# Even layer's order, vector tables padded to 16 rows, the last norm's root taken at the end, x turned first, four places for the neighbourhood bias

**Trace summary.** How to read it: one execution, slowest core, us unless ns; L and a number is a source line. 1 busy time by engine, 2 the same in 40 slices (tenths; PEclk the granted TensorE clock), 3 DMA queues, 4 the chain that set the end, 5 groups by cost and what they waited for, 6 DMA issues and landing times.

```text
span 2949.5 us, 29912 instructions
## 1 busy us (share of the span) xinstructions
PE 2628.6 (89%) x12427; PEld 1823.3 (62%) x12427; DVE 624.9 (21%) x1325; ACT 443.1 (15%) x767; POOL 44.0 (1%) x55
## 2 busy tenths in 40 slices
PE   7999999999999999999999999888889998655656
PEld 7887688888888878888766554333334755212212
DVE  2011321013102231012234641121113153000002
ACT  1001310013002320003213521000002132000001
POOL 0000000000000011000000200000000000000000
PEclk9999999999999999999999999999999999878778
DMA  9446584465447487444421147999998216999996
GB/s 295 150 157 229 169 284 148 155 200 186 154 147 244 154 241 184 155 142 149 134 85 60 65 147 306 422 422 422 422 422 291 101 43 238 422 421 421 422 422 277
DMA packets 277165, 700.85 MB, mean 238 GB/s; under 512 B 16784, under 2 KB 198968, under 8 KB 229624
## 3 DMA queue, kind: packets, MB, share of 16 engines
q1 hardware_dynamic: 270576, 687.52, 63.6%
q10 hardware_dynamic: 4384, 7.54, 0.8%
q0 software_dynamic: 2112, 4.46, 0.7%
HBM read 695.30 MB, written 4.06 MB: 237 GB/s over the span
## 4 chain that ended last, share of the span: by engine, by line
PE 74%; DMA 19%; DVE 3%; issue 1%; ACT 1%; SPq 1%; ACTq 0%; DVEq 0%
PE bank L520 72%; DMA ring<-moe_w 19%; PE bank L529 2%; SPq L2795 1%; ACT AR L2250 1%; DVE AR L1484 0%; ACT L2250 0%; DVE AR L1496 0%; DVE AR L1487 0%; ACTq L2364 0%; DVE XC L1490 0%; DVE H L1490 0%; DVE AR L1490 0%; DVE H L1487 0%; DVE AR L2194 0%
## 5 line engine op out<-in xcount | busy, mean ns | idle before, releaser
L520 PE MATMUL bank<-H,ring 128*128 128x256 f32 (+1 forms) x5120 | 1148.6, 385 | 17.9 <-ACT H L2250 8.1
L520 PEld LDWEIGHTS bank<-H,ring 128*128 128x128 f32 (+1 forms) x5120 | 968.4, 190 | 186.5 <-issue 45.3
L520 PE MATMUL bank<-ring,AR 128*64 128x512 f32 (+2 forms) x2976 | 580.1, 697 | 217.0 <-DMA ring<-moe_w 206.0
L520 PEld LDWEIGHTS bank<-ring,AR 128*64 128x64 f32 (+2 forms) x2976 | 192.2, 139 | 586.2 <-issue 583.0
L520 PE MATMUL bank<-AR,ring 128*128 128x256 f32 (+2 forms) x1504 | 333.5, 380 | 5.1 <-DVE AR L1496 5.1
L520 PE MATMUL bank<-AR 128*64 128x256 f32 (+14 forms) x1152 | 317.0, 445 | 23.5 <-DVE AR L2177 6.2
L520 PEld LDWEIGHTS bank<-AR,ring 128*128 128x128 f32 (+2 forms) x1504 | 283.8, 189 | 47.9 <-DVE AR L1496 5.6
L2250 ACT ACTIVATE AR<-bank 128x512 f32<-128x512 f32 (+3 forms) x201 | 117.1, 586 | 1241.1 <-PE bank L520 863.7
L1484 DVE TENSOR_TENSOR AR<-bank,AR 128x512 f32<-128x512 f32 (+2 forms) x105 | 72.3, 689 | 831.0 <-PE bank L520 790.2
L520 PEld LDWEIGHTS bank<-AR 128*128 128x128 f32 (+7 forms) x1152 | 165.6, 186 | 132.7 <-issue 94.3
L2250 ACT ACTIVATE AR<-AR 128x512 f32<-128x512 f32 (+6 forms) x158 | 97.7, 642 | 874.8 <-DVE AR L1484 787.4
(11 more groups left out here) (111 smaller groups left out, 568.3 us busy)
## 6 DMA issues: line engine op xcount, KB each, us to landing
ring<-moe_w SPq DMA_DIRECT2D x370, 1024.0 KB, 16.1
ring<-ffn_w SPq DMA_DIRECT2D x132, 1024.0 KB, 5.4
ring<-ada_w SPq DMA_DIRECT2D x48, 1024.0 KB, 5.2
ring<-m_w_in SPq DMA_DIRECT2D x26, 1024.0 KB, 10.3
ring<-even_w_in SPq DMA_DIRECT2D x24, 1024.0 KB, 5.1
AR<-moe_w SPq DMA_DIRECT2D x18, 512.0 KB, 5.8
ring<-m_w_out SPq DMA_DIRECT2D x8, 1024.0 KB, 9.2
ring<-ple_gate SPq DMA_DIRECT2D x8, 1024.0 KB, 5.1
```

The lines of the kernel that those rows point to most:

```text
L520: ins = pe.matmul(o, lhsT, rhs, start=start, stop=stop, skip_group_check=True)
```

**Old kernel.**

| what | value |
|---|---|
| time, median of 3 | 2952.39 us |
| the profiled execution | 2951.57 us, span 2949.5 us |
| TensorE matmul busy | 2628.6 us (89%) |
| VectorE, ScalarE, GpSimd busy | 624.9, 443.1, 44.0 us |
| weights and other reads | 695.30 MB, mean 237 GB/s |
| the chain that ended last | PE 74%, DMA 19%, DVE 3%, issue 1%, ACT 1% |

**Computes.**

```python
def first_block(x, p, ...):
    for layer in range(2):
        x = half_ffn(x, ...)                       # x + 0.5 * swiglu(rmsnorm(x)), d_ff 2816
        h = rmsnorm(x, mix_norm[layer])
        x = x + (mixer_gla_rglru(h, ..., lru_lambda, ...) if layer == 0 else mixer_hgrn2(h, ...))
        x = half_ffn(x, ...)
        gate = sigmoid(rmsnorm(x, ple_norm[layer]) @ ple_gate[layer])
        x = x + gate * (p[layer] @ ple_proj[layer])
    return rmsnorm(x, final_norm)

def even_layer(h, hc, w_in, w_out, ..., rpb, ...):          # h: tokens, hc: context
    aq, ak, av, nq, nk, nv = split_cols(h @ w_in, widths)   # w_in: 1024 x 3072
    ...
    a = diff_attention(rope(aq), concat(rope(ak), akc), concat(av, avc), lam)   # 4 heads of 2 x 64
    nb = neighbourhood_attention(nq, nk, nv, nkc, nvc, rpb)                     # 8 heads of 64, bias rpb
    y = concat(subln(a), nb) @ w_out
    ac = diff_attention(aqc, akc, avc, lam)
    nc = softmax_attention(nqc, nkc, nvc)
    return y, concat(subln(ac), nc) @ w_out

def expert_choice_ffn(h, w_router, w1, w3, w2):    # 16 experts, each weight 1024 x 1024
    ...                                            # each expert takes 2 * T / 16 tokens
    hid = silu(xe @ w1) * (xe @ w3)
    return scatter_add((hid @ w2) * gate)

def second_block(x, c, ctx, c_ctx, ...):
    for l in range(2):                             # l 0: even_layer, l 1: odd_layer
        h, hc = modulated norms of x and xc
        x, xc = x + g1 * y, xc + g1c * yc          # attention layer
        x = x + g2 * expert_choice_ffn(h2, ...)    # in layer 0 also for the context xc
    return rms_norm(x, final_norm)
```

**Change tried.** It has six parts. The constants arrive in two pieces, the identity first; the vectors arrive as three tables padded to a multiple of 16 rows, one DMA each; SyncE's ring loads no longer wait for them. x is turned by feature halves and its first matmuls follow each half, while p and the rest of the constants are loaded and turned during the first feed-forward; the logarithm of `lru_lambda` moves from the first mixer's start into that feed-forward. In the even layer the first two score units of x and the context's output projection start one step earlier, the context's neighbourhood outputs are computed two pairs at a time, and the context's expert norm is summed by eight matmuls on TensorE, not by VectorE first. The neighbourhood bias has four places. Each expert stage has one more place outside the ring (`SX`, 1 MB). At the end, the features are scaled by the gain alone and turned while the sum is being made, and the inverse root is applied per token as the last copy's scale.

```diff
+        SX = sb("SX", [P, SLOT])
+        def bias_place(h):
+            return (NBT, TMP)[h % 4 // 2][:, 2 * (h % 2):2 * (h % 2) + 2, :]
         def probs_T(seq, pair):
+            if seq == "c":
+                return AT_E[:, 2 * (pair % 4):2 * (pair % 4) + 2, :]
-        EARLY = [{7: "hot_c", 12: 10240, 13: "h0", 14: "h1", 15: 8192},
-                 {7: 6144, 8: "hot_c", 9: 10240, 10: "xc", 15: 0, 16: 2048, 17: 4096, 19: "h0", 20: "h1"}]
-        ISSUED = [(*range(7), 8, 9, 10, 11, 16, 13, 14, 7, 12, 15), ()]
+        EARLY = [{6: "sx", 7: "hot_c", 12: 10240, 13: "h0", 14: "h1", 15: 8192},
+                 {6: "sx", 7: 6144, 8: "hot_c", 9: 10240, 10: "xc", 15: 0, 16: 2048, 17: 4096, 19: "h0", 20: "h1"}]
+        ISSUED = [(*range(7), 8, 9, 10, 11, 16, 17, 13, 14, 7, 12, 15), ()]
...
TensorE, late_sum:
+                if name == "moe0_c":
+                    pe.wait_ge(sig("c_squares"), 8)
+                    fill(f"norm.{name}", b)
+                    for k in range(KT):
+                        mm(bank[b][:, 0:S], ones, squared(name)[k // 4][:, k % 4, :], k == 0, k == KT - 1, ...)
+                    return
...
TensorE, feed_forward:
                 up(0, after=False)
+                if f == 0:
+                    pe.wait_ge(sig("p_in"), 32)
+                    for l in range(2):
+                        b = fill(f"p{l}", l)
+                        ... turn(bank[b][...], PIN[...])          # 4 turns
TensorE, start:
-            pe.wait_ge(cst_in, 16)
-            pe.wait_ge(vec_in, 16 * sum(len(v) for v, _, _ in VEC_GROUPS))
+            pe.wait_ge(sig("ident_in"), 16)
+            pe.wait_ge(vec_in, 16 * len(VEC_GROUPS))
...
-            pe.wait_ge(x_in, 48)
-            ... p turned, then x turned, by token tile
+            pe.wait_ge(x_in, 16)
+            for g in range(2):                     # feature half
+                for t in range(2):                 # token tile
+                    ... turn(bank[b][...], XIN[:, t, ...])
...
TensorE, attention: output(pair) in "c"
+                            pairs = (pair,)
+                            if kind == "na":
+                                if pair % 2 == 0:
+                                    return
+                                pairs = (pair - 1, pair)
+                            ...
+                            for kt in range(tiles_):
+                                for p in pairs:
+                                    ... mm(bank[b][r0:r1, 0:S], values(...), probs_T(seq, p)[:, kt, :], ...)
+                            return
...
                     issued = 0
+                    if seq == "x":
+                        scores(0)
+                        scores(1)
+                        issued = 2
+                        between(0)
                     for u in range(len(units)):
...
                         if between is not None:
-                            between(u)
+                            between(u + 1 if seq == "x" and u < 11 else u)
...
TensorE, the last norm:
+                    if g == 0:
+                        emptied(pe, "norm.final")
+                        b = fill("deviations", 7)
+                        for t in range(2):
+                            mm(bank[b][:, t:t + 1], STD[0:1, t * P:(t + 1) * P], ones[0:1, 0:1], t == 0, True, ...)
VectorE, moe:
+                        if l == 1:
+                            dve.wait_ge(x_ready, X_AT["moe1"] - KT + 1 + k)
+                            ts(H[:, k, 0:S], XC[:, k, 0:S], column("final_norm_2", k), ALU.mult).then_inc(h_ready, 1)
...
-                norm("final", "final_norm_2", 0)
+                b = filled(dve, "deviations")
+                dve.reciprocal(INVERSE, bank[b][:, 0:2]).then_inc(sig("inverse"), 1)
...
ScalarE, softmaxes:
-                LAG = 2
+                    lag = 1 if seq == "c" else 2
ScalarE, start and mixer0:
-            for n, (vecs, _, _) in enumerate(VEC_GROUPS):
-                row = 0
-                for name, rows in vecs:
-                    act.dma_start(ROWS_IN[row:row + rows, n, :], T[name]).then_inc(vec_in, 16)
-                    row += rows
+            for n, (_, _, rows) in enumerate(VEC_GROUPS):
+                act.dma_start(ROWS_IN[0:-(-rows // 16) * 16, n, :], T[f"vec{n}"]).then_inc(vec_in, 16)
...
-                act.wait_ge(x_ready, X_AT["ffn0"])
-                step(f(LC[:, 8:12], lam, ACT.Abs))
-                step(f(LC[:, 8:12], LC[:, 8:12], ACT.Exp, scale=-1.0))
-                f(LC[:, 8:12], LC[:, 8:12], ACT.Ln, bias=1.0).then_inc(sig("lam_ln"), 1)
(the last three lines now stand at the end of feed_forward(0))
...
ScalarE, the last norm:
-                norm_squares("final", "moe1")
+                for k in range(KT):
+                    act.wait_ge(x_ready, X_AT["moe1"] - KT + 1 + k)
+                    f(SQ[:, k, 0:S], XC[:, k, 0:S], ACT.Square).then_inc(sq_ready, 1)
+                b = filled(act, "norm.final")
+                f(STD[:, 0:S], bank[b][:, 0:S], ACT.Sqrt, bias=const("eps"), scale=1.0 / D).then_inc(free[b], 1)
...
GpSimd:
-                    if h >= 2:
-                        pool.wait_ge(mx_ready, UNITS_BEFORE["x"] + NA_FIRST + 2 * (h - 2) + 2)
+                    if h == 2:
+                        pool.wait_ge(sig("rope"), 2)
+                    if h >= 4:
+                        pool.wait_ge(mx_ready, UNITS_BEFORE["x"] + NA_FIRST + 2 * (h - 4) + 2)
...
SyncE:
+                        elif place == "sx":
+                            if l == 1:
+                                filled(sp, "mla.o7")
...
-            sp.wait_ge(vec_in, 16 * sum(len(v) for v, _, _ in VEC_GROUPS))
-            sp.wait_ge(x_in, 48)
             feed_forward(0)
```

More of the change, by code:

```diff
@@ L283, in two_blocks @@
         SQP = area(0, KT, S)
-        XIN = area(0, 2, D)
-        PIN = area(2048, 4, 256)
+        XIN = area(10240, 2, D)
+        PIN = area(12288, 4, 256)
         ROWS_IN = area(3072, 3, P)
@@ L399, in two_blocks @@
         HIDT, XCUR = area(17024, KT * P), area(18048, KT * P)
-        OUTT = area(8192, 2, D)
+        OUTT, INVERSE = area(8192, 2, D), area(10240, 2)
         nb_dram = nc.dram_tensor("na_bias", (8, 7, GRID, GRID), F32, kind="Internal").ap()
@@ L487, in early_row @@
                 return (flat(PM[:, 2:4, :]), HIDT)[row]
+            if place == "sx":
+                return SX[:, D * row:D * (row + 1)]
             if place in ("h0", "h1"):
@@ L574, in late_sum @@
             def late_sum(name, b):
+                if name == "moe0_c":
+                    pe.wait_ge(sig("c_squares"), 8)
+                    fill(f"norm.{name}", b)
+                    for k in range(KT):
+                        mm(bank[b][:, 0:S], ones, squared(name)[k // 4][:, k % 4, :], k == 0, k == KT - 1,
+                           full[b] if k == KT - 1 else None)
+                    return
                 if name in CTX_NORMS:
-                    pe.wait_ge(sig("c_sum_ready"), CTX_NORMS.index(name) + 1)
+                    pe.wait_ge(sig("c_sum_ready"), 1)
                 else:
@@ L676, in up @@
                         if s == 0 and half == 0:
+                            if f == 0:
+                                pe.wait_ge(cst_in, 16)
                             late_sum(f"ffn{f}", 3)
@@ L694, in feed_forward @@
                 up(0, after=False)
+                if f == 0:
+                    pe.wait_ge(sig("p_in"), 32)
+                    for l in range(2):
+                        b = fill(f"p{l}", l)
+                        for t in range(2):
+                            for k in range(2):
+                                turn(bank[b][:, (2 * t + k) * P:(2 * t + k + 1) * P], PIN[:, 2 * l + t, k * P:(k + 1) * P],
+                                     full[b] if t == 1 and k == 1 else None)
                 if f == 3:
@@ L721, in _ @@
                 turn(bank[n][:, 0:rows], ROWS_IN[0:rows, n, :], full[n])
-            pe.wait_ge(x_in, 48)
-            def turn_tokens(name, b0, src):
+            pe.wait_ge(x_in, 16)
+            for g in range(2):
                 for t in range(2):
[L726 to L739, removed]
+                    b = fill(f"x{t}{g}", 4 + 2 * g + t, counted=False)
+                    for k in range(4):
+                        turn(bank[b][:, k * P:(k + 1) * P], XIN[:, t, (4 * g + k) * P:(4 * g + k + 1) * P],
+                             full[b] if k == 3 else None)
             def out_projection(name, ready):
@@ L989, in output @@
                         if seq == "c":
-                            emptied(pe, f"c.t{pair}")
+                            pairs = (pair,)
[4 more added lines that the diff above has]
+                            for p in pairs:
+                                emptied(pe, f"c.t{p}")
+                            b = fill(f"c.o{pair}", 5)
+                            for kt in range(tiles_):
+                                for p in pairs:
+                                    hp = units[2 * p][1]
```

(125 more changed lines are left out.)

**Outcome.** New time over old: 0.990, so faster.

| | before | after |
|---|---|---|
| time, median | 2952.05 us (2949.77 to 2952.93) | 2922.23 us (2920.33 to 2923.50) |
| ratio | | 0.990, 95% interval 0.9884 to 0.9915 |
| span of the profiled execution | 2949.5 us | 2918.1 us |

The kernel became 29.8 us faster, where 27.5 us had been forecast. The two traces share nearly all of TensorE's long runs of matmuls, so the gain can be read as a lead: the time at which the same piece of work starts or ends, before minus after.

A forecast was written before the change was run, and what follows sets the result against it. The prediction took TensorE's matmul chain to bound most of the kernel and the weight stream to bound the two expert stages. Savings of 9 + 3 + 5 + 5 + 5.5 = 27.5 us gave 2925 us, range 2917 to 2934 us.

The forecast's parts named there:

- The even layer: Even layer's attention and the stage before: some 8 us of TensorE's idle time given back, about 3 us added, net 5 us.
- four bias places: Even layer: with the earlier scores and paired outputs, they should give back some 8 us of TensorE's idle time.
- The eight sum matmuls: Even layer: the matmuls of the context's sum were to cost about 3 us.
- The pairing: Even layer: paired outputs, with four bias places and earlier scores, should give back some 8 us.
- The start: Kernel start: first feed-forward matmul at about 10.5 us instead of 20.71, less p's turns; net 9 us.
- The turns of p: First feed-forward: turning p there, later than before, puts about 1.3 us back on the chain.
- The first mixer: Between the last update of x and the norm: three vector functions with two table loads go, 3 us saved.
- The extra place: Both expert stages: 1 MB more outside the ring leaves the saturated stretch; 2.5 us each at 420 GB/s, 5 us in all.
- The end: Kernel end: turning, scaling, one root and table load leave; two tiny matmuls and a reciprocal enter; net 5.5 us.
- The feared other side: Even layer: TensorE's attention clock falls from 0.93 to 0.8, losing 40 us, 2965 us; chance of slower by over 0.2%: 0.02.

**Why the sum was near and most of its terms were not.**

The forecast was 2925 us from five savings of 9, 3, 5, 5 and 5.5 us; the kernel takes 2922.23 us, 29.8 us less than before. That agreement is in good part luck. One term was three times too small and two were about twice too large.

**The main cause is the attention over the context.** It takes 139.7 us before and 124.6 us after. With its three edits alone (ScalarE's copy of the turned probabilities one unit behind the exponentials instead of two, four places for these copies, outputs two pairs at a time), the kernel before takes 2935.45 us instead of 2952.34. With that copy put back to two units behind in the kernel after, it takes 2934.20 us instead of 2922.23, with TensorE waiting ten times for ScalarE, 10.5 us in all, as before the change. With only the pairing of the outputs undone it takes 2927.05 us. By the traces the shorter lag of the copy is worth 10.3 us of the stage and the pairing 4.8 us, and together that is the whole 15.1 us.

**The even layer was put at 5 us net; it gave 15.8.** The prediction read the busy share of the attention over x, saw 12.7 us of TensorE's time idle at a clock of 0.93 and about as much in the stage before it, and credited four bias places, earlier scores and paired outputs with giving back some 8 us. This is the step that failed. The idle time of the context's stage had the right size, but the prediction never asked who ended each wait. Of its 13.8 us, 10.5 us were ten waits of the turns for ScalarE, and the change of one unit in ScalarE's lag was in the diff and not in the argument at all. The attention over x shrank by only 0.7 us. Of the 12.7 us that were read for it, 4.7 us lie in the 68 us of routing behind it. Its own waits before were for VectorE (5.0 us), for ScalarE (one of 3.3 us) and for nothing that the profile names (2.0 us). With the bias places cut back to two the kernel takes 2922.32 us: those transfers were never waited for. With x's first scores started earlier the one wait of 3.3 us is gone, but the context's output projection, started a step earlier too, now waits 3.1 us for VectorE. The eight sum matmuls take 3.7 us in this stage, where about 3 had been put. No run tried the earlier scores or the sum alone.

**The pairing was credited with ending idle time; it spared work.** Four matmul records with 64 output columns take 1.08 us; eight that alternate between the two halves of the partitions take 1.08 us too. The Trainium skill says in "TensorE: Matmul & The Clock Gate", section "Why this matters for your kernels", that matmuls with few output columns run at the same time when each one's output lies in its own column group; here the factor is two, by the times just given. The kernel gained nothing in waits from it: with the pairing undone the stage is 4.8 us longer, all of it in TensorE's busy time.

**The start was put at 9 us; 3.65 us of lead are left at the end of the first feed-forward.** The first matmul of the first feed-forward came at 13.36 us (20.71 before) and not at 10.5. The three tables of vectors were issued by 3.3 us and the last landed at 8.94. The first weight loads are now in flight beside them, which may be why, but this was argued and not tried. The first 32 matmuls, which now follow x half by half, take 7.91 us where they took 7.14. After that TensorE waits 1.79 us for the second piece of the constants, because the `ones` tile of the first norm's sum is in it and its transfer, issued only at 15.00 us among x's squares, takes 8.0 us. The prediction never priced its landing. The turns of p, moved into the feed-forward, cost 1.04 us, where 1.3 had been put.

**The first mixer was right:** 3 us had been put for taking the logarithm of a small vector out of its start, and the lead over the kernel before grows there by 2.74 us. Two table loads of 1.28 us and three small functions left the chain. The norm's squares now begin with the first update of x.

**The extra place, one more megabyte loaded ahead outside the ring, was put at 2.5 us for each expert stage; it gave nothing in the first and 2.7 us in the second.** The step that failed reads a stretch at 422 GB/s as bound by its stream from the first byte. In the first stage TensorE, not the stream, sets the pace at first: it uses the first weights at 1759.66 us, is busy for 51.1 of the next 52.3 us, and the first long wait for weights begins only at 1812.27. By then the extra megabyte has been used, and using it freed no slot of the ring for the next load. In those 52.3 us the stream carried 346 GB/s with the extra place and 365 GB/s with it taken away, which is about 1 MB less, so it stands where it stood: the wait is 16.12 us with the place and 15.97 without. In the second stage that first wait is 17.4 us with the place and 20.0 us without it. There TensorE reaches the wait 15.7 us after it uses the first weights (2465.80 to 2481.54), and over the last 22.2 us before the wait the stream carried 264 GB/s with the place and 215 without, so there the megabyte is not lost again.

**The end was put at 5.5 us; it gave 4.75.** The scaling, one of the two table loads with its function, and most of the turning did leave the chain; the other table load of 1.28 us and the root are still on it: from the last update of x to the end of the span it takes 8.7 us (2909.39 to 2918.1), and took 13.0 us (2936.46 to 2949.5). What remained of the turning is its second half, which stands in TensorE's order behind the two small matmuls: 1.04 us on the chain.

The feared other side, a clock falling to 0.8 in the attention, did not happen: in the attention over x the granted clock went from 0.91 to 0.95.

The start, the first mixer and the end were not run apart. What is said of them rests on the two traces.

**What to carry to other kernels.**

Idle time of the right size is not yet a cause. In a new kernel, list who ended each wait of the engine that bounds the stage, count how many there are, and look in the diff for the line that moves that engine's instruction. Where a copy frees the only bank of a transposing engine, its place in the copying engine's program, one unit earlier or later, can be worth more than many transfers: here 12.0 us, where two more bias places were worth nothing. In this kernel a buffer loaded ahead paid only where the stream was already behind when the buffer was used. So ask what bounds the kernel between that use and the first long wait for data, and not what the share of the whole stretch is.

**What the runs showed of the hardware that was not expected.**

Matmuls of 64 output columns whose outputs alternate between partitions 0 to 63 and 64 to 127 of one bank ran at twice the rate of the same matmuls on one half: eight records in 1.08 us against four in 1.08 us, and 4.8 us over a stage with eight such outputs.

Small transfers that shared the start with the weight stream took long to land: 242.5 KB of constants 8.0 us, and a table of 48 KB 6.5 us. In the kernel before, with no weight loads in flight yet, 306.5 KB of constants took 5.1 us and a vector of 48 KB 3.8 us. No run changed this alone.
